# The order of the K and Q weight loads, and the second norm's scaling and transposes placed elsewhere, in a hybrid attention and Fourier layer

## The edit

K's weights (`wslot[3]`) are issued one modulation step into the Fourier stage, so behind the last load of the first shift's `w_ada` pieces. The first shifts of that stage's end (tiles 0 to 3) stand before the last `project_v`. Q's first block (`wslot[0]`) is issued at tile 1 of the K stage, not at tile 9. In the second norm, tile t-1's product with its root stands after tile t's addition and statistics; the first group's transposes go over tiles 5, 6 and 7 (two, three and three pairs of column blocks); tiles 4 to 7 have their products after tile 7; and in the first group VectorE copies both halves of every second pair.

```diff
         v_evac(NT - 1)
-        wslot[3] = load_wb(w_in[:, 3 * 512:4 * 512])
...
             if c < 3:
                 next(g_sh)
+                if c == 0:
+                    wslot[3] = load_wb(w_in[:, 3 * 512:4 * 512])
                 next(g_sh)
                 for i in FP[c + 1]:
                     fold(i)
             else:
                 for _ in g_sh:
                     pass
+                S.alias('shb', ['ada2'])
+                S.alias('ext', ['ada2'])
+                shift_rows(modcol[:, 0, :, 0:1], 'modcol0')
+                for g0, g1 in ((0, 2), (2, 4)):
+                    for kc in range(16):
+                        shift('act' if kc % 3 == 1 else 'dve', kc, g0, g1)
             bank = project_v(m_)
...
-        S.alias('shb', ['ada2'])
-        S.alias('ext', ['ada2'])
-        shift_rows(modcol[:, 0, :, 0:1], 'modcol0')
         for i in range(16):
             mm(PS(6), SHB[:, i, :], wbv(wslot[5])[:, i, :], i == 0, i == 15, ['shb', 'wb%d' % wslot[5]], ['ps6'])
-        for g0, g1 in ((0, 2), (2, 4), (4, 8)):
-            for kc in range(16):
-                shift('act' if kc % 3 == 1 else 'dve', kc, g0, g1)
+        for kc in range(16):
+            shift('act' if kc % 3 == 1 else 'dve', kc, 4, 8)
...
             if t >= 2:
                 next(g4)
-            if t == 9:
+            if t == 1:
                 wslot[0] = load_wb(w_in[:, 0:512])
...
-                    if a == 0:
+                    if a == 0 or (g == 0 and kp % 2 == 0):
...
                     n2[t] = norm2_stats(t)
-                    if t == 5:
-                        norm2_flip(0, range(0, 4))
-                    if t == 6:
-                        norm2_flip(0, range(4, 8))
-                        norm2_x(4, n2[4])
-                        norm2_x(5, n2[5])
-                    if t not in (4, 5):
-                        norm2_x(t, n2[t])
+                    if 1 <= t <= 4:
+                        norm2_x(t - 1, n2[t - 1])
+                    if t >= 5:
+                        norm2_flip(0, (range(0, 2), range(2, 5), range(5, 8))[t - 5])
+                    if t == 7:
+                        for i in range(4, 8):
+                            norm2_x(i, n2[i])
```

## What the kernel has to compute

```python
mod_lat = (silu_c @ w_ada[layer] + b_ada[layer])[:, None, :]        # (B, 1, 6D)
sh1, sc1, gt1, sh2, sc2, gt2 = jnp.split(mod_lat, N_MOD, axis=-1)
h = modulate(rmsnorm(x, g1), sh1, sc1)
q, k, v, u = split_proj(h @ w_in)
q = apply_axial_rope(rmsnorm(heads(q, N_Q_HEADS), q_g), tabs)
k = apply_axial_rope(rmsnorm(heads(k, N_KV_HEADS), k_g), tabs)
attn = latent_attention(q, k, v, kc, vc)
four = fourier_mix(u, w_f)
x = x + gt1 * (jnp.concatenate([attn, four], axis=-1) @ w_out)
h2 = modulate(rmsnorm(x, g2), sh2, sc2)
x = x + gt2 * sq_relu_mlp(h2, w1, w2)
return rmsnorm(x, final_norm_g)
```

## Where the time went without the edit

| | before |
|---|---|
| time, median of 3 | 1749.67 us |
| time of the profiled execution | 1748.87 us |
| its span, slowest core | 1747.3 us |
| spans of the eight cores | 1736.9 to 1747.3 us |
| TensorE busy | 1579.0 us (90%) |
| VectorE busy | 718.5 us (41%) |
| ScalarE busy | 570.3 us (33%) |
| GpSimd busy | 420.5 us (24%) |
| chain that ended last | PE 73%, DMA 12%, DVE 7%, issue 3%, ACT 2% |
| DMA of `w_ada` in that chain | 9% |

### Its profile

One profiled execution on the slowest core, in us unless ns is written; L12 is line 12 of the kernel. 1 busy time (PEld: TensorE's weight loads), 2 busy tenths in 40 slices (PEclk: granted clock), 3 DMA queues, 4 the chain that ended last, 5 costly groups with the idle time before them and its releaser, 6 DMA issues.

```text
span 1747.3 us, 28023 instructions; the slowest of 8 cores (1736.9 to 1747.3 us)
## 1 busy us (share of the span) xinstructions
PE 1579.0 (90%) x9252; PEld 788.6 (45%) x9252; DVE 718.5 (41%) x1134; ACT 570.3 (33%) x946; POOL 420.5 (24%) x238
## 2 busy tenths in 40 slices
PE   0179789698999999998899999999999999999996
PEld 0045334344666666444444444444444444444443
DVE  0057667477233222364233333333333333333226
ACT  1046145233888888104511111111111111111133
POOL 1000025243100010040033133431334214342230
PEclk9999999899999999999999999999999999999998
DMA  7999947484983979553632654446453563536614
GB/s 143 172 257 252 165 74 120 86 122 70 170 146 71 148 138 153 159 83 49 97 49 49 97 74 72 69 78 97 66 80 59 87 97 56 88 51 96 114 35 165
DMA packets 90685, 185.82 MB, mean 106 GB/s; under 512 B 3888, under 2 KB 63024, under 8 KB 86832
## 3 DMA queue, kind: packets, MB, share of 16 engines
q0 software_dynamic: 78640, 142.65, 53.1%
q1 hardware_dynamic: 11904, 41.39, 7.1%
HBM read 318.28 MB, written 8.39 MB: 187 GB/s over the span
## 4 chain that ended last, share of the span: by engine, by line
PE 73%; DMA 12%; DVE 7%; issue 3%; ACT 2%; POOL 1%; DVEq 0%; POOLq 0%; SPq 0%; ACTq 0%
PE psum L283 71%; DMA arena<-w_ada 9%; DVE arena L290 3%; DMA arena<-qkg 2%; DVE arena L638 1%; PE psum L287 1%; DMA arena<-x_own 1%; DMA arena<-w 1%; ACT arena L391 1%; DVE arena L296 1%; POOL arena L290 1%; DVE arena L431 1%; ACT arena L640 0%; DVE arena L981 0%; ACT arena L642 0%
## 5 line engine op out<-in xcount | busy, mean ns | idle before, releaser
L283 PE MATMUL psum<-arena 128*128 128x512 bf16 (+5 forms) x8572 | 1542.4, 348 | 131.1 <-DMA arena<-w_ada 73.5
L283 PEld LDWEIGHTS psum<-arena 128*128 128x128 bf16 (+3 forms) x8572 | 745.1, 99 | 898.7 <-issue 191.1
L290 DVE TENSOR_TENSOR arena<-psum,arena 128x512 f32<-128x512 f32 (+2 forms) x602 | 408.5, 715 | 633.3 <-PE psum L283 590.5
L290 POOL TENSOR_TENSOR arena<-arena 128x2048 bf16<-128x2048 bf16 (+1 forms) x104 | 312.0, 3014 | 355.8 <-DMA arena<-w 247.4
L1084 ACT ACTIVATE arena<-psum 128x512 f32<-128x512 f32 x128 | 75.3, 588 | 656.7 <-PE psum L283 656.7
L841 ACT ACTIVATE arena<-psum 128x768 bf16<-128x768 f32 x288 | 226.5, 810 | 43.8 <-PE psum L283 36.6
L280 POOL DMA_DIRECT2D arena<-w_ada x48 | 36.1, 752 | 392.3 <-PE psum L283 361.6
L290 DVE TENSOR_TENSOR arena<-arena 128x256 f32<-128x256 f32 (+3 forms) x163 | 104.4, 640 | 28.4 <-ACT arena L1151 10.8
L391 ACT ACTIVATE arena<-arena 128x2048 bf16<-128x2048 f32 x26 | 49.6, 1908 | 190.0 <-DVE arena L290 108.1
L280 POOL DMA_DIRECT2D arena<-w x24 | 25.4, 1057 | 296.6 <-PE psum L283 253.1
L1086 ACT ACTIVATE arena<-arena 128x512 bf16<-128x512 f32 x128 | 80.6, 629 | 12.1 <-ACT arena L1084 0.4
(11 more groups left out here) (44 smaller groups left out, 262.4 us busy)
## 6 DMA issues: line engine op xcount, KB each, us to landing
arena<-w_ada POOLq DMA_DIRECT2D x48, 1024.0 KB, 13.9
arena<-w POOLq DMA_DIRECT2D x24, 2048.0 KB, 17.1
arena<-x_own SPq DMA_DIRECT2D x16, 1024.0 KB, 17.0
arena<-w_in POOLq DMA_DIRECT2D x7, 2048.0 KB, 21.8
arena<-w POOLq DMA_DIRECT2D x8, 1536.0 KB, 13.6
arena<-x_oth SPq DMA_DIRECT2D x8, 1024.0 KB, 12.3
out<-arena SPq DMA_DIRECT2D x16, 512.0 KB, 2.8
arena<-w_out POOLq DMA_DIRECT2D x3, 2048.0 KB, 19.0
```

Source lines behind the costliest of these rows:

```text
L283: S.add('pe', lambda e, o_=out, l=lhsT, r=rhs, a=start, b=stop, kw=kw: e.matmul(o_, lhsT=l, rhs=r, start=a, stop=b, **kw), reads=reads, wr ...
L290: S.add(eng, lambda e, o_=out, a=in0, b=in1, op=op: e.tensor_tensor(out=o_, in0=a, in1=b, op=op), reads=reads, writes=writes)
```

## Timing with the edit

The kernel now needs 2.3% less time.

The changed kernel takes 1708.28 us (median) beside 1748.38 us for the kernel before, run with it on the same chip: a ratio of 0.9769, with a 95% interval of 0.9747 to 0.9791, so 40.1 us or 2.3% less. The forecast was 1711 us, 1701 to 1726. The times given are medians over all executions, while the ratios and their intervals leave out executions in which the cores of one die ran at a lower clock.

A forecast was written before the change was run, and what follows sets the result against it. TensorE was taken to set the end, so its idle time counts: 13 + 2.5 + 13 + 10.5 = 39 us off, none hidden by a later stage, giving 1711 us, range 1701 to 1726.

The forecast's parts named there:

- K's block behind the last piece of the first shift: Fourier stage: with the last `w_ada` piece issued before K's 2 MB, TensorE's 13.1 us idle goes, 13 us gained.
- Shifts before the last Fourier product: Start of K, which waits for these shifts on VectorE: placing them earlier takes about 2.5 us more off.
- Q's block at tile 1: K stage: the 14.60 us wait and slow products behind it go, 17 us less 4 given back, 13 us.
- The second norm: Second norm to MLP: of 13.5 us of TensorE waits 2 to 3 us are left, 10 to 11 us gone.
- The strongest way to slower: K's later block or Q's ahead of the pieces makes TensorE wait longer, ending at 1760 us; slower given 0.02.

## Afterwards

### Why the prediction was right

The kernel got 40.1 us faster (ratio 0.9769, 0.9747 to 0.9791) because two weight loads of 2 MB each no longer make TensorE wait for a 1 MB piece of `w_ada` queued behind them: together 28 us, in about equal halves (with the two load moves alone, the kernel before went from 1744.04 to 1715.72 us). The second norm gave some 10 us. The forecast was 1711 us, from four terms of 13, 2.5, 13 and 10.5 us; three of them held and one came to about 1 us.

**K's block behind the last piece of the first shift, forecast 13 us: right.** The reading was that TensorE's 13.1 us of idle time in the Fourier stage, with full DMA engines, are a queue's order, and not lack of bandwidth, because K's block is not needed before K starts. With this load alone put back the kernel took 1718.61 us, 13.8 us over the change by the ratios, and the wait was there again (12.04 us). The step that could have failed was that K's block would then come too late. It did not: on the slowest core the piece landed after 10.8 us where it had taken 30.3, and the block after 26.0 where it had taken 25.3 (27.7 beside 23.9 as a mean of the cores), and TensorE waited for it on no core. The Trainium skill ("DMA: Bandwidth & Descriptors", section "Two DMAs through the same engine are not ordered") says that within one queue of one DMA engine descriptors start in order, and that completion is another matter. In both traces the load that was issued first also landed first, which agrees; no row here shows the starts themselves.

**Shifts before the last Fourier product, forecast 2.5 us: wrong, it is worth about 1 us.** The step was that the wait of 3.28 us for VectorE at the start of K comes off the end. The wait did go; but with this part alone put back the kernel took 1705.32 us, a ratio of 0.9773 beside 0.9769, and attention started only 0.9 us later than in the same code with the part in, on one chip. (The whole times, uncertain by almost 5 us, would not rule out 2.5.) A K stage that starts earlier runs into VectorE's work that is still to be done: its first transposes wait 1.14, 0.28, 0.18 and 0.82 us for the rotated tiles, waits that do not stand in the kernel with the shifts back. A wait at a stage's entry was priced as if the engine it waited for had then been free.

**Q's block at tile 1, forecast 13 us: right, and for the stated reason.** With this load alone put back to tile 9 the kernel took 1718.67 us, 14.0 us over the change by the ratios, with the wait of 13.28 us and 20 products in 6.05 us behind it in place of 3.96. The forecast took 4 us off for pieces that would start behind the block's tail; the trace after has 2.58 us of that on its slowest core, up to 4.67 on another. That the block had to go into the idle stretch, and not merely out of the piece's way, was the weakest part of the reading, and I had expected otherwise when I put it behind the last piece instead, at tile 13: 1715.45 us on a chip where the kernel before took 1744.04, only about 2 us better than at tile 9 by the ratios, which their intervals do not separate. The long wait at a piece was then gone, and Q's first product waited 9.79 us for the block, with the DMA engines at 0.99 to 1.10 of their time. Most of this wait is not lack of room: the block lands after some 18 us as a mean even in the idle stretch, 20 where the engines are full, and it was issued only some 10 us before it was needed. So two things count here: that the block stands ahead of no piece that is needed soon, and that it is issued at least its own landing time before its use. Tile 1 gives it both, and idle engines besides; whether an early place without idle engines would do was not tried.

**The second norm, forecast 10 to 11 us: right.** With the old norm, the stretch from the last exponential to the end took 1040.5 to 1041.5 us in three kernels, with the new one 1029.6 to 1031.7 in five, 10.2 us between the means. (By the whole time of the kernel with the norm put back, 1712.54 us, it is 8.2 us, with an uncertainty of almost 5 us either way.) The forecast was that 2 to 3 us of about 13.5 us of waits are left. It is more: on the slowest core 2.57 us, 0.34 and 0.69 at the second group, 3.6 us in all, and up to 4.8 on others. The forecast had also missed what the clock adds: in the kernel before, 29 transposes after a 5 us wait took 3.13 us, beside 29 in 1.78 after a short one. The new order does not shed all of that, as its products behind the 2.57 us wait run at a granted clock of 0.50. Whether the order or the extra copies on VectorE carry it was not tried separately.

**The sum.** 13.8, 14.0, 10.2 and 0.9 make 39 of the 40.1 us; the rest is inside the ratio's interval, which is 3.8 us wide either way. That the forecast's 39 came so near is partly luck, since the errors of its four terms (0.8, 1.6, 1.0 and 0.3 us) nearly cancel, and no whole time here tells such amounts apart. Nothing of the gains was given back later: attention takes the same time and the MLP follows on TensorE. The strongest way to slower, that K's later block or Q's earlier one costs more than the waits, did not occur, since TensorE never waited for K's block and Q's met idle DMA engines.

### What to carry to other kernels

Where an engine waits for a small load while the DMA engines are full, look at what was issued just ahead of it in the same queue, and when that is needed: a big block with slack goes behind the small one if its own landing time still fits before it is needed (here some 20 us for 2 MB), and otherwise into an earlier stretch in which the engines idle; the DMA share by stretch shows such a stretch, and the rows from issue to landing give the time. A wait at the entry of a stage is worth its length only if the engine it waits for has slack later in that stage. Undoing one part at a time and reading milestones at the same lines in all cores separates parts of 10 us where whole times, on different chips, leave 4 to 5 us open.

### What was not expected of the hardware

- Letting 1 MB ahead of K's 2 MB took the block's time to landing from 23.9 to 27.7 us, as a mean of the cores, and the piece's from 29.4 to 13.2. The DMA engines moved 157 to 171 GB/s per core in either order; where a load stands decides mostly about the small one.
- The lower clock cost 1.4 us more at one wait: 29 transposes after 5.07 us of idle took 3.13 us (108 ns each), 29 after 1.44 us took 1.78 (61 ns each). In the kernel before, the granted clock is 0.51 from 816.9 to 819.8, where the slow ones run (the lower level, 1.2 GHz), and 1.00 from 847.0 to 848.6, where the fast ones do. The Trainium skill ("TensorE: Matmul & The Clock Gate", section "Wait — 56ns, not 53.3ns?") gives 106.7 ns for a product of 128 columns at 1.2 GHz and 55.6 at 2.4, which agrees with the first and is near the second.
- Q's block of 2 MB took 20.1 us to land when issued in the idle stretch and 21.2 us when issued late in the stage, on the slowest cores of two chips (18.0 and 20.4 as means on one chip): the load itself was little slower, only there was no time left for it.
